# The second adaptive row's column sums split between the folded norm and the end of q, k, v

## The diff under test

The 48 column sums are split. Eight run where all ran before, eight behind the new mean of the folded norm, and 32 behind q, k, v and the transposes of v, into bank 7; the attention's first product waits for what VectorE makes of them. The folded norm's second statistic is now summed on TensorE from both sums of squares (with columns `mean` and `EPS / D`), so that one square root and one reciprocal give `both_scale`; the mean, root, reciprocal and spread that belong to norm 3 alone come later, the spread between the two blocks of `lead`. `acc2` is now two pieces of 3072 columns, and VectorE's loop over the GLU is cut into 6 and 4 turns.

```diff
-A_XR, A_HID, A_ACC2, A_T, A_SQ = 0, 4096, 15360, 21504, 23552
+A_XR, A_HID, A_ACC2, A_ACC2B, A_T, A_SQ = 0, 4096, 18432, 25088, 21504, 23552
...
-        def lead(pe, b, h_from, ctx_product=None):
+        def lead(pe, b, h_from, ctx_product=None, between=None):
...
                     if k == DC - 1:
                         last.then_inc(half_used, 1)
+            if between:
+                between()
             pe.wait_ge(lo_done, b + 2)
...
+            def column_sums(bank, f0, f1):
+                for f in range(f0, f1):
+                    at = f % 24 * 128
+                    last = nc.tensor.matmul(ps[bank][:, f:f + 1], acc2[f // 24][:, at:at + 128], ones[:, 0:1], start=True, stop=True)
+                return last
+
             pe.wait_ge(down_free, 1)
             pe.wait_ge(ada_used, 48)
-            for f in range(48):
-                last = nc.tensor.matmul(ps[0][:, f:f + 1], acc2[:, f * 128:(f + 1) * 128], ones[:, 0:1], start=True, stop=True)
-            last.then_inc(col_done, 1)
+            column_sums(0, 0, 8)
             pe.wait_ge(down_free, 8)
             pe.wait_ge(sqf_used, 8)
+            pe.wait_ge(sq_used, 32)
             for t in range(4):
-                nc.tensor.matmul(ps[4][:, 4 + t:5 + t], SQF[:, 2, t * P:(t + 1) * P], con_("mean")[:, 0:1], start=True, stop=True)
+                part = slice(t * P, (t + 1) * P)
+                nc.tensor.matmul(ps[4][:, 4 + t:5 + t], SQF[:, 2, part], con_("mean")[:, 0:1], start=True, stop=False)
+                last = nc.tensor.matmul(ps[4][:, 4 + t:5 + t], SQ2[:, 2, part], con_("epsmean"), start=False, stop=True)
+            last.then_inc(both_mean, 1)
+            column_sums(0, 8, 16).then_inc(col_done, 1)
+            pe.wait_ge(both_done, 1)
+            spread(pe, None, 5, of=both_scale).then_inc(scale_out, 1)
             mean(pe, 3, SQ2, 4)
-            pe.wait_ge(fold, 4)
-            spread(pe, 3, 5, of=both_scale).then_inc(scale_out, 1)
-            spread(pe, 3, 6).then_inc(scale_out, 1)
             pe.wait_ge(mod2_ready, 1)
-            lead(pe, B_QKV, 16)
+            lead(pe, B_QKV, 16, between=lambda: spread(pe, 3, 6).then_inc(scale_out, 1))
             rest(B_QKV, F_QKV, 3)
...
             pe.wait_ge(v2_free, 4)
             pe.wait_ge(tile_free, F_O)
+            column_sums(7, 16, 48).then_inc(col_done, 1)
+            pe.wait_ge(mod2_ready, 2)
             attention2_pe(pe)
...
+            act.wait_ge(both_mean, 1)
+            nc.scalar.activation(f_root, ps[4][:, 4:8], ACT.Sqrt, bias=con_("epseps")).then_inc(both_root, 1)
             root(act, 3, 4)
-            act.wait_ge(fold, 2)
-            nc.scalar.activation(f_root, fcol, ACT.Sqrt, bias=con_("eps")).then_inc(fold, 1)
             act.wait_ge(mod2_ready, 1)
             affine(act, 2, lambda c: gain3[:, c:c + 1], lambda c: mod2[:, c:c + 1], XN2, HB2)
...
             add_squares(dve, 3, 7, SQ2)
+            dve.wait_ge(both_root, 1)
+            nc.vector.reciprocal(both_scale, f_root).then_inc(both_done, 1)
             dve.wait_ge(col_done, 2)
-            link(nc.vector.tensor_tensor(mod2, ps[0][:, 0:48], par_("adab2"), ALU.add))
+            link(nc.vector.tensor_tensor(mod2[:, 0:16], ps[0][:, 0:16], par_("adab2")[:, 0:16], ALU.add))
...
-            scale_of(dve, 3)
-            dve.wait_ge(scale_done, 4)
-            nc.vector.tensor_tensor(fcol, rcol[3], rcol[3], ALU.mult).then_inc(fold, 1)
-            dve.wait_ge(fold, 1)
-            nc.vector.tensor_tensor(fcol, fcol, ps[4][:, 4:8], ALU.mult).then_inc(fold, 1)
-            dve.wait_ge(fold, 3)
-            link(nc.vector.reciprocal(both_scale, f_root))
-            nc.vector.tensor_tensor(both_scale, both_scale, rcol[3], ALU.mult).then_inc(fold, 1)
             dve.wait_ge(scale_out, 4)
             normalise(dve, 2, XR, XN2, HB2, 5)
+            scale_of(dve, 3)
             dve.wait_ge(scale_out, 5)
...
+            dve.wait_ge(col_done, 3)
+            link(nc.vector.tensor_tensor(mod2[:, 16:48], ps[7][:, 16:48], par_("adab2")[:, 16:48], ALU.add))
+            nc.vector.scalar_tensor_tensor(out=gain4, in0=mod2[:, 32:40], scalar=1.0, in1=par_("ffnpre"), op0=ALU.add, op1=ALU.mult)
+            nc.vector.tensor_tensor(post1, mod2[:, 16:24], par_("mixpost"), ALU.mult)
+            nc.vector.tensor_tensor(post2, mod2[:, 40:48], par_("ffnpost"), ALU.mult).then_inc(mod2_ready, 1)
             attention2_dve(dve, link)
```

More of the change, by code:

```diff
@@ L56 @@
 CCOL, _at = {}, 0
-for _n, _w in [("ident", 128), ("trif", 128), ("trib", 128), ("ones", 128), ("mean", 128), ("mean512", 128), ("eps", 1)]:
+for _n, _w in [("ident", 128), ("trif", 128), ("trib", 128), ("ones", 128), ("mean", 128), ("mean512", 128), ("eps", 1), ("epseps", 1), ("epsmean", 1)]:
     CCOL[_n] = (_at, _w)
@@ L195, in build @@
         X, XR, HC = A(A_X, DC, S), A(A_XR, DC, S), A(A_HCTX, DC, CTX)
-        acc1, acc2 = A(A_ACC1, 4096), A(A_ACC2, 6144)
+        acc1, acc2 = A(A_ACC1, 4096), [A(A_ACC2, 3072), A(A_ACC2B, 3072)]
         HID, YN = A(A_HID, FC, S), A(A2_Y, DC, S)
@@ L301, in down_products @@
                     last.then_inc(half_used, 1)
-        root_done, sink_ready, scale_done, scale_out, sqf_done, sqf_used, fold = map(sem, (
-            "root_done", "sink_ready", "scale_done", "scale_out", "sqf_done", "sqf_used", "fold"))
+        root_done, both_mean, scale_done, scale_out, sqf_done, sqf_used, both_root = map(sem, (
+            "root_done", "both_mean", "scale_done", "scale_out", "sqf_done", "sqf_used", "both_root"))
+        both_done = sem("both_done")
         rcol = {r: small[:, 1000:1004] for r in range(7)}
-        rcol[1], fcol, f_root, both_scale = small[:, 1016:1018], small[:, 1004:1008], small[:, 1008:1012], small[:, 1012:1016]
+        rcol[1], f_root, both_scale = small[:, 1016:1018], small[:, 1008:1012], small[:, 1012:1016]
         def squares(act, r, c, src, buf, n=S):
@@ L349, in spread @@
         def spread(pe, r, bank, n=S, of=None):
-            pe.wait_ge(scale_done, r + 1)
+            if r is not None:
+                pe.wait_ge(scale_done, r + 1)
             col = rcol[r] if of is None else of
@@ L1454, in add_ada2 @@
                 dve.wait_ge(ada_in[s], 16 * ((24 + j) // 2 - 3) + 8 * off)
-                dst = acc2[:, bass.ds(256 * j + 256 * off, 256)]
+                dst = acc2[j // 12][:, bass.ds(256 * (j % 12) + 256 * off, 256)]
                 for k in range(8):
@@ L1636, in gated @@
                                         ALU.mult).then_inc(tile_free, 1)
[L1638 to L1642, removed]
+            for first, turns in ((0, 6), (12, 4)):
+                with dve.Fori(0, turns) as i:
+                    link.loop(i, 2 * 8)
+                    gated(first, i)
+                    gated(first + 1, i)
+                    link.end(turns)
             gated(20)
@@ L1664, in _ @@
             add_squares(dve, 3, 7, SQ2)
+            dve.wait_ge(both_root, 1)
+            nc.vector.reciprocal(both_scale, f_root).then_inc(both_done, 1)
             dve.wait_ge(col_done, 2)
-            link(nc.vector.tensor_tensor(mod2, ps[0][:, 0:48], par_("adab2"), ALU.add))
+            link(nc.vector.tensor_tensor(mod2[:, 0:16], ps[0][:, 0:16], par_("adab2")[:, 0:16], ALU.add))
             link(nc.vector.scalar_tensor_tensor(out=gain3, in0=mod2[:, 8:16], scalar=1.0, in1=par_("mixpre"), op0=ALU.add, op1=ALU.mult))
[L1668 to L1671, removed]
-            scale_of(dve, 3)
-            dve.wait_ge(scale_done, 4)
-            nc.vector.tensor_tensor(fcol, rcol[3], rcol[3], ALU.mult).then_inc(fold, 1)
-            dve.wait_ge(fold, 1)
-            nc.vector.tensor_tensor(fcol, fcol, ps[4][:, 4:8], ALU.mult).then_inc(fold, 1)
-            dve.wait_ge(fold, 3)
-            link(nc.vector.reciprocal(both_scale, f_root))
-            nc.vector.tensor_tensor(both_scale, both_scale, rcol[3], ALU.mult).then_inc(fold, 1)
+            nc.vector.tensor_tensor(gain3, gain3, par_("final"), ALU.mult).then_inc(mod2_ready, 1)
             dve.wait_ge(scale_out, 4)
             normalise(dve, 2, XR, XN2, HB2, 5)
+            scale_of(dve, 3)
             dve.wait_ge(scale_out, 5)
@@ L1770, in constants @@
                           np.full((P, P), 1.0 / D, f32), np.full((P, P), 1.0 / 512, f32),
-                          np.full((P, 1), EPS, f32)], axis=1)
+                          np.full((P, 1), EPS, f32), np.full((P, 1), EPS * EPS, f32), np.full((P, 1), EPS / D, f32)], axis=1)
     mask = np.zeros((P, 3, 8, 32), f32)
```

## What the kernel has to compute

```python
def first_block(...):                       # D_MODEL 1024, SEQ 512
    ...
    x = x + g2 * conv_glu(...)
    return rms_norm(x, final_norm_w)        # x * rsqrt(mean(x * x) + EPS) * w

def second_block(x, c, ...):
    mod = (silu(c) @ ada_w + ada_b)[:, None, :]
    sh1, sc1, g1, sh2, sc2, g2 = jnp.split(mod, 6, axis=-1)
    h = rmsnorm(x, mix_norm_pre) * (1.0 + sc1) + sh1
    y = windowed_gqa_sink(h, att_w_qkv, att_w_o, att_sink, rel_bias)
    x = x + g1 * rmsnorm(y, mix_norm_post)
    h = rmsnorm(x, ffn_norm_pre) * (1.0 + sc2) + sh2
    y = swiglu(h, ffn_w_in, ffn_w_out)
    return x + g2 * rmsnorm(y, ffn_norm_post)
```

## Baseline

| what | value |
|---|---|
| time before, median of 3 runs | 1532.44 us (1532.32 to 1532.9) |
| the profiled execution's own time | 1530.2 us |
| its span | 1528.4 us |
| PE busy | 1406.1 us (92%) |
| PEld, DVE, ACT, POOL busy | 74%, 43%, 36%, 41% |
| chain that ended last, by engine | PE 82%, DVE 7%, POOL 4%, issue 3%, ACT 2%, DMA 1% |
| of it the 48 column sums (PE bank L1227) | 1% |

### Profiler output for the unedited kernel

One profiled execution on the slowest core, in us unless ns is written; L12 is line 12 of the kernel. 1 busy time (PEld: TensorE's weight loads), 2 busy tenths in 40 slices (PEclk: granted clock), 3 DMA queues, 4 the chain that ended last, 5 costly groups with the idle time before them and its releaser, 6 DMA issues.

```text
span 1528.4 us, 17743 instructions
## 1 busy us (share of the span) xinstructions
PE 1406.1 (92%) x6432; PEld 1130.5 (74%) x6432; DVE 651.7 (43%) x1173; ACT 555.5 (36%) x807; POOL 634.2 (41%) x516
## 2 busy tenths in 40 slices
PE   8699997898678899999899989999979999999995
PEld 1588866686677678888688888655768888888884
DVE  1563478576842665554711163476232000001115
ACT  2512423473322544344222262477235232323221
POOL 0233254124634254545445554433242444444642
PEclk9799998899989899999999979999969999999997
DMA  9124552600012145545422232200111232222221
GB/s 396 55 99 173 194 193 105 166 1 1 1 56 110 64 185 219 206 178 194 192 83 108 82 138 83 83 2 1 52 59 55 85 107 84 108 86 107 83 82 55
DMA packets 26979, 165.45 MB, mean 108 GB/s; under 512 B 2688, under 2 KB 4992, under 8 KB 8496
## 3 DMA queue, kind: packets, MB, share of 16 engines
q1 hardware_dynamic: 24912, 150.10, 26.7%
q10 hardware_dynamic: 2016, 14.68, 2.7%
HBM read 162.64 MB, written 6.32 MB: 111 GB/s over the span
## 4 chain that ended last, share of the span: by engine, by line
PE 82%; DVE 7%; POOL 4%; issue 3%; ACT 2%; DMA 1%; POOLq 0%; SPq 0%; DVEq 0%; ACTq 0%
PE bank L246 46%; PE bank L285 16%; PE bank L1089 3%; PE bank L583 2%; PE bank L563 2%; PE bank L1067 2%; PE bank L444 2%; POOL arena L761 1%; PE bank L1227 1%; POOL arena L763 1%; PE bank L1149 1%; PE bank L573 1%; PE bank L423 1%; PE bank L424 1%; PE bank L354 1%
## 5 line engine op out<-in xcount | busy, mean ns | idle before, releaser
L239 POOL TENSOR_TENSOR w_lo<-w_raw,w_hi 128x512 fp32r<-128x512 f32 x368 | 499.2, 1387 | 693.0 <-ACT w_hi L230 683.1
L246 PE MATMUL bank<-h_hi,w_hi 128*128 128x512 f32 x1120 | 443.9, 396 | 22.6 <-POOL w_lo L239 8.7
L246 PE MATMUL bank<-h_lo,w_hi 128*128 128x512 f32 x1120 | 439.5, 392 | 0.0
L246 PE MATMUL bank<-h_hi,w_lo 128*128 128x512 f32 x1120 | 439.4, 392 | 0.0
L230 ACT ACTIVATE w_hi<-w_raw 128x2048 fp32r<-128x2048 f32 x92 | 176.2, 1915 | 439.4 <-PE bank L285 172.1
L246 PEld LDWEIGHTS bank<-h_hi,w_hi 128*128 128x128 f32 x1120 | 212.8, 190 | 71.9 <-issue 17.2
L246 PEld LDWEIGHTS bank<-h_hi,w_lo 128*128 128x128 f32 x1120 | 212.3, 190 | 44.8
L246 PEld LDWEIGHTS bank<-h_lo,w_hi 128*128 128x128 f32 x1120 | 212.6, 190 | 43.3
L285 PE MATMUL bank<-h_hi,w_hi 128*128 128x512 f32 x352 | 138.0, 392 | 7.2 <-DVE arena L1635 6.3
L285 PE MATMUL bank<-h_lo,w_hi 128*128 128x512 f32 x352 | 137.7, 391 | 0.0
L285 PE MATMUL bank<-h_hi,w_lo 128*128 128x512 f32 x352 | 137.5, 391 | 0.0
(11 more groups left out here) (222 smaller groups left out, 1661.5 us busy)
## 6 DMA issues: line engine op xcount, KB each, us to landing
w_raw<-w_dram SPq DMA_DIRECT2D x92, 1024.0 KB, 4.8
ada_ring<-ada_dram SPq DMA_DIRECT2D x30, 1024.0 KB, 4.8
ada_ring<-ada_dram ACTq DMA_DIRECT2D x14, 1024.0 KB, 4.7
arena<-ada_dram SPq DMA_DIRECT2D x4, 1024.0 KB, 9.4
arena<-x_dram SPq DMA_DIRECT2D x2, 2048.0 KB, 11.5
bias_copies<-bias_rows SPq DMA_DIRECT2D x1, 4096.0 KB, 26.3
arena<-bias_copies SPq DMA_DIRECT2D x1, 3072.0 KB, 11.3
out_dram<-arena SPq DMA_DIRECT2D x8, 256.0 KB, 2.1
```

Of the source, the lines that this page charges most:

```text
L239: last = nc.gpsimd.tensor_tensor(w_lo[b % 2][:, part], w_raw[b % 2][:, part], w_hi[b % 2][:, part], ALU.subtract)
L246: last = nc.tensor.matmul(bank[:, :], w[:, ft, k, :], x[:, k, :], start=k == 0 and m == 0, stop=k == DC - 1 and m == 2)
```

## On the chip

Run time went up by 1.1%.

| what | before | after |
|---|---|---|
| time, median | 1532.67 us (4 runs, 1532.32 to 1536.25) | 1550.09 us (4 runs, 1548.2 to 1553.55) |
| ratio after to before | | 1.0111, 95% interval 1.0093 to 1.0128 |
| span of the profiled execution | 1528.4 us | 1551.8 us |
| TensorE matmuls busy | 1406.1 us (92%) | 1416.9 us (91%) |

The account below looks back on a forecast made before the run. The prediction took TensorE's chain of waits from the norm to the attention as the bound. Its terms, 2.6 + 1.0 + 0.7 + 9.5 + 0.7 = +14.5 us, gave about 1546.5 us, range 1541 to 1550.

Parts of the forecast that it names:

- Taking sums out of the norm's stretch gains nothing, because GpSimd's sum of the folded squares ends at the same moment.: At the norm: moving 40 column sums away only uncovers an equal wait for GpSimd's sum, ending at 895.32; gain about nothing.
- Eight sums between mean and spread, and a root ahead of the affine work, make the lead 2.6 us later.: Norm, behind the joint mean: spread 1.2 us later, then norm 3's root waits for spread and mean; affine +2.6 us.
- The spread of norm 3 inside the lead costs 1.0.: In the lead: the spread of norm 3, hidden before, now stands inside it; +1.0 us, half of 2.09, at full clock.
- A later return of the clock adds 0.7.: TensorE's full clock may return later after the norm; about +0.7 us.
- 32 sums behind q, k, v cost 9.5 us.: Behind q, k, v, after VectorE's copies: 64 unhidden matmuls, 6.4 to 12.8 us; taken as 9.5, clock falling partway.
- VectorE's four operations add 0.7.: Ahead of the attention, which waits for four small VectorE operations; +0.7 us.
- The rival of the forecast: At the norm: GpSimd's rough spans hide a sum ready some 10.5 us earlier; about 1528 us; chance of faster 0.03.

## Looking back

### Why the prediction of 1546.5 us had the direction and the mechanism, and where it was too small

The main cause of the 17.4 us: the 32 column sums were moved from a place where they were free to one where nothing hides them. At the norm they ran while TensorE had to wait for GpSimd's sum anyway; with these 32 left out of the kernel before, it took 1531.13 us against 1531.69. Behind q, k, v they delay the attention by all of their 13.72 us and by 0.63 us of VectorE's operations behind them, 14.35 of the 18.1 us by which its start moved. The other 3.77 us arise ahead of that: 1.75 of them up to the lead, with eight sums left between mean and spread, and 2.02 within q, k, v. With all 48 sums back at the norm and the rest of the change kept, the changed kernel took 1533.74 us instead of 1550.09, against 1531.69 of the kernel before beside it.

Point by point:

- *Taking sums out of the norm's stretch gains nothing, because GpSimd's sum of the folded squares ends at the same moment.* Right. In the changed kernel TensorE was idle for 14.09 us, released by GpSimd's last addition, and the joint mean began 15.92 us behind the first sum, before 16.02.
- *Eight sums between mean and spread, and a root ahead of the affine work, make the lead 2.6 us later.* Right in kind, too large: the spread came 0.90 us later where I had 1.2, the lead 1.75. I added the recorded length of each block of small matmuls (2.09 and 1.84 us), though in the chain they overlap, with 1.92 and 1.51. With the eight sums put in front, the spread and the lead started 2.7 us earlier.
- *The spread of norm 3 inside the lead costs 1.0.* It cost 0.89 us at the full clock.
- *A later return of the clock adds 0.7.* The forecast gave no row for this size. The lead ran at the granted clock 0.5 for its first 3.4 us, and the stretch from lead to transposes grew by 2.02 us, of which 0.89 is that spread: 1.13 us.
- *32 sums behind q, k, v cost 9.5 us.* This is the term that was mis-sized: 13.72 us. I had the 64 records at 0.1 us (full clock) for a part and at 0.2 for the rest. All but the first one or two ran at the half clock (64 records in 13.72 us are 0.214 us each): TensorE had first stood idle 2.5 us for VectorE's copies, and the clock fell 2.7 us behind the transposes, 0.15 us after the sums began. With the same 32 sums issued ahead of that wait, they took 10.76 us. The belief behind the term was that such sums keep the full clock for a while, as they had run at it for 5.0 us at the norm. The traces show that they kept nothing. At the norm the clock fell just as late in the changed kernel, where TensorE was idle from 1.84 us on, as in the kernel before, where the sums went on: in all six kernels traced, 5.0 to 5.2 us behind the first column sum. The windows from 4 to 6 us behind it, before and then after:

```profile
883.45:884.45 1.00, 1.00 (x11) 1.00 (x10) 1.00 (x2) 1.00 (x3) 0.49 (x1) 0.98 0.00 0
884.45:885.45 1.00, 1.00 (x6) 1.00 (x6) 1.00 (x2) 1.00 (x3) 0.86 (x2) 0.50 0.00 0
```

```profile
889.08:890.08 1.00, 0.00 (x0) 0.00 (x0) 1.00 (x2) 1.00 (x3) 0.49 (x1) 0.98 0.00 0
890.08:891.08 1.00, 0.00 (x0) 0.00 (x0) 1.00 (x2) 1.00 (x3) 0.86 (x2) 0.50 0.00 0
```

- *VectorE's four operations add 0.7.* 0.63 us.

The terms measured, 1.75 + 0.89 + 1.13 + 13.72 + 0.63 = 18.1 us, stand against the forecast 14.5 and the medians' 17.4. (The forecast's own sum is a little off as well: 14.5 on top of 1532.44 is 1546.9, not 1546.5.) The measured 1550.09 us lies 0.09 us above the top of the stated range, 1550: the range, too, was built on the belief that a good part of the sums would go at the full clock.

The rival of the forecast was that GpSimd's recorded spans hid a sum that was ready 10.5 us earlier. The run without the 32 sums excludes it: TensorE stood idle for 12.34 us there, released by GpSimd's addition, and the time did not fall.

On the clock, the granted clock of these traces shows two levels, 0.50 and 1.00 of full speed, that is 1.2 and 2.4 GHz, and mixtures in windows that hold a change. The Trainium skill, page "TensorE: Matmul & The Clock Gate", Part 1, says that "the default state is throttled, and activity releases the throttle", and that the point at which it is released varies from run to run. The traces agree with the first for dense matmuls: the full clock came back 3.4 us into the changed kernel's lead. Recorded busy time alone did not bring it: in the kernel before, TensorE was busy with column sums for 11 us without a gap at the granted clock 0.50. The traces show a variation in the fall as well: in the 32 sums behind q, k, v, counted from the end of the transposes, the clock fell after 2.7 us in the changed kernel, 2.8 us with the sums issued ahead of the wait, and 4.1 us in the kernel with 16 sums first at the norm.

### What to carry to other kernels

Before small work is moved off a busy engine's critical stretch, look at what else ends there: the chain named 15.79 us of column sums, but GpSimd's sum ended 0.08 us before them, so no more than about 0.1 us of the cut could come back. Then price the work at its new place with the clock of that place: here it fell 3 to 5 us behind the last dense matmuls or transposes, whether the engine waited or did small work. And ask what covers it; work that is put between a wait and its user is paid in full. A good shelter is a wait that the engine has in any case: 16 to 48 sums fitted into the norm's wait without cost.

### What the runs showed of the hardware that I had not expected

- TensorE was recorded busy throughout with one-column matmuls (1.00 of 1.00 us in each window from 982 to 985, with the 32 sums issued ahead of the wait) and its granted clock still fell from 1.00 to 0.50, as late as where it stood idle. At the norm too the fall came 5.0 to 5.2 us behind the first column sum in all six kernels, with the sums running or the engine idle. Busy time alone didn't keep it.
- After a run of small matmuls at the half clock, 6.1 us of dense matmuls passed ahead of the full clock in the run with all 48 sums at the norm, and 3.4 us in the changed kernel. In the kernel before, the spreads of both norms stood in one block of 16 matmuls of 128 columns, and the lead began at the full clock. A tie between the two was not tested.
- A lead that starts earlier isn't all gain: with it 2.7 us earlier, 1.3 us went back into a longer stretch at the half clock. The full clock didn't come earlier with it: in the four kernels with the rebuilt norm it came 32.3 to 32.5 us behind the first column sum, whether the lead had begun at 26.2 or at 28.9 us. What ties it there was not tested. Two of these windows, from 32 to 33 us, in the run with all 48 sums at the norm and in the changed kernel:

```profile
913.71:914.71 1.00, 1.00 (x5) 0.81 (x4) 0.87 (x2) 1.00 (x2) 0.00 (x0) 0.85 0.98 350
```

```profile
917.08:918.08 1.00, 1.00 (x5) 0.88 (x4) 0.87 (x3) 1.00 (x3) 0.00 (x0) 0.86 1.06 396
```

- Unchanged code in the first attention differed by several us between executions in which the full clock came back at different times (0.91 and 0.68 in the same 20 us), as much as the smaller terms of this study. Only times counted from a common event inside the trace could size them.
